# Phase one of a hybrid decoder block: two projections as plain row blocks, a decay matrix from running sums, one joined gate-bias product

**Profiler page.** How to read it: one execution, slowest core, us unless ns; L and a number is a source line. 1 busy time by engine, 2 the same in 40 slices (tenths; PEclk the granted TensorE clock), 3 DMA queues, 4 the chain that set the end, 5 groups by cost and what they waited for, 6 DMA issues and landing times.

```text
span 504.0 us, 7908 instructions; the slowest of 8 cores (492.8 to 504.0 us)
## 1 busy us (share of the span) xinstructions
PE 471.2 (94%) x3089; PEld 337.9 (67%) x3089; DVE 252.5 (50%) x685; ACT 181.4 (36%) x306; POOL 130.9 (26%) x102
## 2 busy tenths in 40 slices
PE   0879999999978999999999999999999989999995
PEld 0768868888866999999877887777357423443331
DVE  1773546758789881258624686348951511000311
ACT  4635646655764423432333322432224300001200
POOL 5521113444675352115541041111300100000000
PEclk9989999999987999999999999999999888888887
DMA  8693325566755133261520801999999999999950
GB/s 214 136 260 118 108 61 148 144 166 173 209 142 150 38 85 85 44 168 42 107 62 3 235 16 27 293 317 340 332 320 323 272 352 323 344 329 313 342 199 21
DMA packets 62630, 92.75 MB, mean 184 GB/s; under 512 B 5505, under 2 KB 46578, under 8 KB 62594
## 3 DMA queue, kind: packets, MB, share of 16 engines
q1 hardware_dynamic: 62594, 92.26, 62.3%
HBM read 91.99 MB, written 0.26 MB: 183 GB/s over the span
## 4 chain that ended last, share of the span: by engine, by line
PE 67%; DVE 13%; issue 12%; SPq 3%; DMA 3%; POOL 1%; ACT 1%; DVEq 0%; POOLq 0%; ACTq 0%
PE ps L1534 21%; PE ps L1576 12%; PE ps L1552 12%; PE ps L1896 6%; PE ps L1713 5%; PE ps L1505 3%; PE ps L1673 2%; PE ps L1621 1%; DMA alog<-in_a_log 1%; DVE ps L1351 1%; PE ps L1683 1%; PE ps L1522 1%; DMA raw<-in_w_in 1%; DVE prod L1361 1%; SPq L717 1%
## 5 line engine op out<-in xcount | busy, mean ns | idle before, releaser
L775 POOL TENSOR_TENSOR w_lo<-raw,w_hi 128x1024 fp32r<-128x1024 f32 x22 | 54.7, 2485 | 71.8 <-ACT w_hi L884 71.8
L1534 PE MATMUL ps<-hl,w_hi 128*128 128x512 f32 x224 | 69.3, 391 | 1.0 <-DVE hl L1135 1.0
L1552 PE MATMUL ps<-w_hi,hl 128*128 128x256 f32 x280 | 52.6, 287 | 0.0
L1159 DVE SCALAR_TENSOR_TENSOR cv<-ps,prm,cv 128x511 f32<-128x511 f32 (+5 forms) x72 | 43.9, 614 | 16.1 <-ACT cv L915 14.0
L1534 PE MATMUL ps<-hl,ext_hi 128*128 128x512 f32 x160 | 49.7, 392 | 0.0
L1534 PEld LDWEIGHTS ps<-hl,w_hi 128*128 128x128 f32 x224 | 41.6, 188 | 10.4 <-issue 1.2
L1552 PEld LDWEIGHTS ps<-w_hi,hl 128*128 128x128 f32 x280 | 43.8, 191 | 0.6 <-issue 0.5
L1534 PE MATMUL ps<-hl,w_lo 128*128 128x512 f32 x112 | 43.7, 390 | 0.0
L1552 PE MATMUL ps<-w_lo,hl 128*128 128x256 f32 x140 | 39.9, 285 | 0.0
L884 ACT ACTIVATE w_hi<-raw 128x1024 fp32r<-128x1024 f32 x25 | 26.5, 1059 | 24.1 <-PE ps L1552 13.2
L1534 PEld LDWEIGHTS ps<-hl,ext_hi 128*128 128x128 f32 x160 | 29.5, 188 | 5.9
(11 more groups left out here) (352 smaller groups left out, 956.7 us busy)
## 6 DMA issues: line engine op xcount, KB each, us to landing
raw<-in_w_in SPq DMA_DIRECT2D x40, 512.0 KB, 5.3
raw_ext<-in_w_in SPq DMA_DIRECT2D x12, 512.0 KB, 6.1
raw_late<-in_w_in SPq DMA_DIRECT2D x8, 512.0 KB, 10.9
raw_head<-in_w_in SPq DMA_DIRECT2D x7, 512.0 KB, 5.2
kv<-in_w_branch_a SPq DMA_DIRECT2D x5, 512.0 KB, 15.1
raw_late<-in_w_gate SPq DMA_DIRECT2D x5, 512.0 KB, 13.5
raw_late<-in_w_up SPq DMA_DIRECT2D x5, 512.0 KB, 19.1
kv<-in_w_down SPq DMA_DIRECT2D x5, 512.0 KB, 17.3
```

The lines of the kernel that those rows point to most:

```text
L775: pool.tensor_tensor(split_of(n, 1), raw_of(n), split_of(n, 0), ALU.subtract)\
L1159: last = dve.scalar_tensor_tensor(out=cv[:, u % 2, tap:n], in0=src[:, 0:n - tap], scalar=prm[:, col:col + 1], in1=cv[:, u % 2, tap:n], op0 ...
L1534: last = pe.matmul(ps[:, bank, :], slot(b, wl, k * P, P), hl[:, k, xl, :], start=(k, n) == (0, 0), stop=(k, n) == (KT - 1, 2))
L1552: last = pe.matmul(dst(at), hl[:, k, xl, t * P:(t + 1) * P], slot(first + s, wl, n * WIDE, WIDE), start=(s, n, m) == (0, 0, 0) and at % 2 ...
```

**Timings so far.**

| | before |
|---|---|
| time, median of 3 runs | 504.55 us (503.2 to 526.1) |
| time of the profiled execution | 505.72 us |
| span of its slowest core (7) | 504.0 us (cores 492.8 to 504.0) |
| granted clock, cores 0 to 5 | 0.977 to 0.983 |
| granted clock, cores 6 and 7 | 0.94 |
| TensorE busy | 471.2 us, 94% |
| VectorE, ScalarE, GpSimd busy | 252.5, 181.4, 130.9 us |
| DMA moved | 92.75 MB, mean 184 GB/s |

**Task.**

```python
proj = h @ w_in            # columns: gq gk gv | gz | ga gb | fq fk fv | ff | fo | mga mgb
qkv = jax.nn.silu(causal_depthwise_conv(jnp.concatenate([gq, gk, gv], axis=-1), conv_w))
g = -jnp.exp(a_log) * jax.nn.softplus(ga + dt_bias)
beta = jax.nn.sigmoid(gb)
# gated delta rule, in chunks of tokens
gc = jnp.cumsum(g, axis=-1)
diff = gc[..., :, None] - gc[..., None, :]
decay = jnp.where(tri, jnp.exp(jnp.where(tri, diff, 0.0)), 0.0)
# forgetting attention
cum = jnp.cumsum(log_f, axis=1)
sc = jnp.einsum('bqhd,bkhd->bhqk', q_i, k) * scale
sc = sc + c_i[..., :, None] - cum_k[:, :, None, :]
o_b = o_b * jax.nn.sigmoid(fo)
```

**Patch.** fq and fo are loaded as 16 row blocks (128 rows of weights, 1024 columns, float32), into buffers of their own, and multiplied as they are with the core's 64 tokens (`h_own`, the sum of the two parts) stationary; their 512 columns of each half go to the two halves of the partitions of one bank. The four steps of fq, then those of fo, stand between the convolutions with gq. The small weights are loaded behind the first blocks, and their product, now 16 matmuls with high and low parts side by side in one stationary block, stands behind the second phase-one item; `fold` adds the parts on the way back. The decay matrix comes from running sums of g, high and low, in a float32r product, with a bfloat16 product that adds the mask; the mask on GpSimd falls away. The two matmuls that add the forget bias become one.

```diff
+    plains, PLAIN = [], ("fq", "fo")
+
+    def plain_item(kind, n, col):
+
+        at = w_in[0].rearrange("(k p) n -> p k n", p=P)
+        plains.extend(at[:, k, col:col + D] for k in range(n * STEP, (n + 1) * STEP))
+        return Item(kind, n, len(plains) - STEP, STEP)
+
+    STEP = 2
+    NSTEP = KT // STEP
+    own_items = [part for n in range(D // WIDE) for part in
+                 (("gq", n, GQ), *[(kind, n % 2 * 2 + s, col) for kind, col in (("fq", FQ), ("fo", FO))[n // 2:n // 2 + 1]
+                                   for s in range(2)])]
     phase1, left = [], list(own_items)
-    TAIL, ALONE_CONVS = 4, 5
+    TAIL, ALONE_CONVS = 2, 5
...
-            kind, k, at = left.pop(0)
-            phase1.append(wide_item(kind, k, (w_in, at)))
-    for kind, k, at in left:
-        phase1.append(wide_item(kind, k, (w_in, at)))
+            phase1.append(own_item(*left.pop(0)))
+    for some in left:
+        phase1.append(own_item(*some))
...
-            wsm = sb("wsm", [P, KT, P])
-            wsm_hi = sb("wsm_hi", [P, KT, P], F32R)
-            wsm_lo = sb("wsm_lo", [P, KT, P], F32R)
-            pad_own = sb("pad_own", [P, 15 * P])
-
-            h_own = sb("h_own", [P, KT, P], F32R)
+            wsm = sb("wsm", [P, KT, LINE])
+            wsm2 = sb("wsm2", [P, KT, 2 * LINE], F32R)
+            fold = sb("fold", [P, LINE])
+            pad_own = sb("pad_own", [P, 32 * P + P - LINE])
+
+            h_own = sb("h_own", [P, KT, OWN])
...
+        def plain_slot(b):
+
+            return (spare[:, 0, :], flat(probs[:, :, :]), flat(pT[:, :, :]), flat(Yn[:, :, :]), flat(Vb[:, :, :]),
+                    nat[:, 1, :])[b % len(plain_loaded)]
+
+        def plain_copy(kind):
+
+            at = PLAIN.index(kind) * T
+            return nat[:, 0, at:at + T]
...
+        SMALL_AT, BACK_AT, GATE_AT, SUMS_AT = 1, 2, 3, 5
...
-        ROWS_AT, DECAY_AT = LAST_CONV - 1, LAST_CONV + 3
+        ROWS_AT, DECAY_AT = LAST_CONV - 4, LAST_CONV + 1
...
+            load(0)
...
-            w_cols = w_in[0].rearrange("(k p) n -> p k n", p=P)
-            sp_.dma_start(wsm[:, :, 0:2 * H], w_cols[:, :, GA:GA + 2 * H]).then_inc(small_loaded, 16)
-            sp_.dma_start(wsm[:, :, 2 * H:32], w_cols[:, :, FF:FF + FH]).then_inc(small_loaded, 16)
...
+            w_cols = w_in[0].rearrange("(k p) n -> p k n", p=P)
+            sp_.dma_start(wsm[:, :, 0:2 * H], w_cols[:, :, GA:GA + 2 * H]).then_inc(wsm_loaded, 16)
+            sp_.dma_start(wsm[:, :, 2 * H:32], w_cols[:, :, FF:FF + FH]).then_inc(wsm_loaded, 16)
...
-            for b in range(BASE_RAW, ALONE + 11):
+            def load_plain(b):
+
+                past(sp_, plain_done, b + 1 - len(plain_loaded))
+                sp_.dma_start(plain_slot(b), plains[b]).then_inc(plain_loaded[b % len(plain_loaded)], 16)
+
+            begun_loads = BASE_RAW
+            for it in phase1:
+                if it.kind not in PLAIN:
+                    upto = ahead_of(it.last) + 1
+                    for b in range(begun_loads, upto):
+                        load(b)
+                    begun_loads = upto
+                else:
+                    for b in range(it.first, it.last + 1):
+                        load_plain(b)
+            for b in range(begun_loads, ALONE + 11):
...
+            def decay_rows(c):
+
+                past(pool, E_exp, c)
+                pool.tensor_tensor(gm[:, :, :], gneg[:, c * C:(c + 1) * C].unsqueeze(1).broadcast_to([P, H, C]),
+                                   heads(head_eye[:, :]), ALU.mult).then_inc(gm_ready, 1)
+
             for i, it in enumerate(phase1):
-                lows(ahead_of(it.last))
                 if i == ROWS_AT:
-                    pool.wait_ge(gate_sums, 2)
-                    pool.tensor_tensor(gm[:, :, :], after[:, :].unsqueeze(1).broadcast_to([P, H, C]),
-                                       heads(g[:, 0:H]), ALU.mult).then_inc(gm_ready, 1)
-
-            def decay_rows(c):
-
-                past(pool, E_exp, c)
-                pool.tensor_tensor(gm[:, :, :], after[:, :].unsqueeze(1).broadcast_to([P, H, C]),
-                                   heads(g[:, c * H:c * H + H]), ALU.mult).then_inc(gm_ready, 1)
-
-            def decay_mask(c):
-
-                pool.wait_ge(E_cut, 4 * c + 4)
-                pool.wait_ge(L_ready, H * (c + 1))
-                pool.tensor_tensor(E[:, :, :], E[:, :, :], low[:, :].unsqueeze(1).broadcast_to([P, H, C]),
-                                   ALU.mult).then_inc(E_masked, 1)
...
-                act.wait_ge(block_done, it.last + 1)
                 bank = bank_of[i]
                 if it.kind == "conv":
+                    act.wait_ge(block_done, it.last + 1)
                     conv_begin(conv_seq["w", i], H + it.n, ps[:, bank, :], kv[:, :, it.n, :], T)
-                else:
-
+                elif it.kind == "gq":
+
+                    act.wait_ge(block_done, it.last + 1)
                     m = own_of[i]
-                    past(act, own_taken, m - 1)
-                    if it.kind == "gq":
-                        act.activation(stg[:, m % 2, :], ps[:, bank, 0:WIDE], ACT.Copy).then_inc(half_copied, 1)
-                    else:
-                        act.activation(stg[UP, m % 2, :], ps[LO, bank, 0:WIDE], ACT.Copy).then_inc(half_copied, 1)
+                    if m > 1:
+                        act.wait_ge(own_turned, turn_of[GQ_AT[m - 2]] + 1)
+                    act.activation(stg[:, m % 2, :], ps[:, bank, 0:WIDE], ACT.Copy).then_inc(half_copied, 1)
                     highs(ahead_of(it.last))
+                elif it.n == NSTEP - 1:
+                    act.wait_ge(plain_done, it.last + 1)
+                    act.activation(plain_copy(it.kind), ps[:, bank, :], ACT.Copy).then_inc(half_copied, 1)
...
-            for xl in range(2):
-                copy(h_own[:, :, xl * OWN:(xl + 1) * OWN], hl[:, :, xl, T - OWN:T].bitcast(F32))\
-                    .then_inc(own_split, 1)
-            dve.wait_ge(small_loaded, 16 * 5)
-            dve.wait_ge(wsm_zero, 1)
-            copy(wsm_hi[:, :, :], wsm[:, :, :]).then_inc(wsm_ready, 1)
+            lows(1)
+            dve.tensor_tensor(h_own[:, :, :], hl[:, :, 0, T - OWN:T].bitcast(F32), hl[:, :, 1, T - OWN:T].bitcast(F32),
+                              ALU.add).then_inc(own_split, 1)
+            dve.wait_ge(wsm_loaded, 16 * 2)
+            copy(wsm2[:, :, 0:LINE], wsm[:, :, :]).then_inc(wsm_ready, 1)
...
+                elif it.kind == "gq":
                     lows(ahead_of(it.last))
                 if i - 1 in turn_of:
                     own_turns(i - 1)
                 if i == BACK_AT:
                     dve.wait_ge(small_back, 1)
+                    dve.wait_ge(small_loaded, 16 * 3)
...
-                    copy(cumn_hi[:, :], cum[:, :]).then_inc(cum_ready, 1)
+                    dve.memset(cumn[:, :].bitcast(F32), 0.0).then_inc(cum_ready, 1)
                     dve.wait_ge(cum_ready, 2)
-                    dve.tensor_tensor(cumn_lo[:, :], cum[:, :], cumn_hi[:, :].bitcast(F32), ALU.subtract)\
+                    copy(cumn[0:FH, :], cum[:, :]).then_inc(cum_ready, 1)
+                    dve.wait_ge(cum_ready, 3)
+                    dve.tensor_tensor(cumn[LINE:LINE + FH, :], cum[:, :], cumn[0:FH, :].bitcast(F32), ALU.subtract)\
                         .then_inc(cum_ready, 1)
-                    dve.wait_ge(cum_ready, 3)
+                    dve.memset(gsum[0:OWN, :].bitcast(F32), 0.0).then_inc(gsum_zero, 1)
+                    dve.memset(gsum[OWN:P, :].bitcast(F32), 1.0).then_inc(gsum_zero, 1)
+                    dve.memset(gneg[0:OWN, :], 1.0).then_inc(gsum_zero, 1)
+                    dve.memset(gneg[OWN:P, :], 0.0).then_inc(gsum_zero, 1)
+                    dve.wait_ge(gsum_zero, 4)
+                    copy(gsum[G_HI, :], ps[G_HI, 4, :]).then_inc(cum_ready, 1)
+                    dve.wait_ge(cum_ready, 5)
+                    dve.tensor_tensor(gsum[G_LO, :], ps[G_HI, 4, :], gsum[G_HI, :].bitcast(F32), ALU.subtract)\
+                        .then_inc(cum_ready, 1)
+                    dve.tensor_scalar(gneg[N_HI, :], gsum[G_HI, :].bitcast(F32), -1.0, None, ALU.mult)\
+                        .then_inc(cum_ready, 1)
+                    dve.wait_ge(cum_ready, 7)
+                    dve.tensor_scalar(gneg[N_LO, :], gsum[G_LO, :].bitcast(F32), -1.0, None, ALU.mult)\
+                        .then_inc(cum_ready, 1)
+                    dve.wait_ge(cum_ready, 8)
...
-                        dve.wait_ge(E_masked, 1)
...
-            def paired(dst, first, lhs):
-
-                for s in range(2):
-                    low_done(pe, first + s)
-                    for n in range(HALF):
-                        for wl in range(2):
-                            last = pe.matmul(dst, lhs(s * HALF + n), slot(first + s, wl, n * WIDE, WIDE),
-                                             start=(s, n, wl) == (0, 0, 0), stop=(s, n, wl) == (1, HALF - 1, 1))
-                    last.then_inc(block_done, 1)
```

(98 more changed lines are left out.)

140 lines of the change are left out of this document (70 added, 70 removed).

**Outcome.** Run time went down by 3.2%.

| | before | after |
|---|---|---|
| time, median | 504.06 us of 4 runs | 487.6 us of 4 runs (487.01 to 487.99) |
| ratio | | 0.9684 (95% interval 0.9648 to 0.9721) |
| time of the profiled execution | 505.72 us | 487.34 us |
| span of its slowest core | 504.0 us (core 7) | 485.6 us (core 3) |
| spans of all cores | 492.8 to 504.0 us | 475.8 to 485.6 us |

The kernel is 16.5 us faster. TensorE's busy time fell by 8.0 us, less than half of that, and this fall too holds time that the low clock had added to matmuls behind a wait. The rest was waiting. In some executions of every kernel some cores run at a lower granted clock and the time is longer (526.1 us once, among the four of the kernel before); the ratios leave the slow ones out.

What follows compares the result with a forecast made beforehand. TensorE was taken to bound phase one. Savings of 10.6 us of work and 11 us of waiting, 21.6 us, less 2 us for new waits, led to a forecast of 485 us, between 474 and 497.

Steps and rivals of the forecast that it cites:

- Waits and clock in phase one: At 25 to 40 and 145 to 165 us, TensorE's idle time and low clock: 14 us, perhaps 11 really won.
- The gate-logit product: In phase one, the small product falls from 7.4 us for 24 matmuls to 3.6 us for 16: 3.8 us less.
- The work of fq and fo: In phase one, fq and fo fall from 15.0 us to some 14 us at full clock: 1 us less.
- All this lies ahead of phase two, or inside its full TensorE stretch: Where the savings lie: 10.6 us of work and 11 us of waiting, all counted in the forecast time.
- 4 us of the decay products: Decay products take 9.2 us; 16 matmuls at 0.23 us are 3.7 us, of which a 4 us gain is counted.
- 1.8 us of the forget bias: The forget bias loses 8 TensorE matmuls at 0.23 us: 1.8 us less.
- I take off 2 us for new waits: An allowance of 2 us against the summed gain, for waits the change might add; no place named.
- The feared queue: Row blocks hold back convolution loads in one in-order queue: 1.5 us lost on each of 16 blocks, about 508 us.

**Why the prediction was right but too large.**

**The main cause.** The kernel is 16.5 us faster, 504.06 to 487.6 us, because TensorE no longer waits for helpers in phase one, and to a smaller part because it has less to do there. Phase two begins 14.3 us earlier (162.7 to 148.4 us, medians of the cores). Put back one after the other, the parts of the change are worth 6.2 us for fq and fo as plain row blocks, 4.3 us for the smaller gate-logit product, and 4.9 us for the order of the beginning, while the preparation of the new decay takes back 0.7 us; these medians add up to 14.7 us. The parts are not independent: with the new decay in place the order of the beginning was worth 6.7 us.

- **Waits and clock in phase one (14 us there, 11 counted as won, less 2 us for new waits): right in kind, and 9 us net were forecast where about 10 came.** TensorE was idle for 3.1 us at 25 to 40 us with a clock of 0.89, and for 4.5 us at 145 to 165 us with clocks of 0.67 and 0.84. The runs give 4.9 us for the order of the beginning and 6.2 us for fq and fo, with the new wait of 2.0 us already taken off, less the 0.7 us. That it is the splitting of weights which had held TensorE back was shown on the kernel before itself. From the end of the gate-logit product to phase two it took 127.1 us. Without the low parts of fq and fo it took 122.8 us, and without high and low parts 120.7 us, with loads, matmuls and order as they were; with fq and fo as plain row blocks it took 120.9 us. So the whole of the 6.2 us is the splitting. The forecast named VectorE and GpSimd as those that are waited for; about 2 us of it were won only when ScalarE's high parts were left out too.
- **The beginning.** With the decay put back in both kernels, putting back the old order of the beginning moved the start of phase two from 147.7 to 152.6 us and the time from 490.4 to 494.7 us. In the old order TensorE stood until 26.6 us, and 16 matmuls took 5.27 us after that wait on one core (3.7 to 5.7 us by the core) instead of 3.70 us. About 1 us of the 4.9 us is that the first convolution block began later, at 18.4 instead of 17.4 us. The Trainium skill, page "TensorE: Matmul & The Clock Gate", section "What's actually happening", says that idle time lowers the granted clock and activity releases it again; the trace agrees, with 0.89 in the window of that wait and 1.00 in the same window where TensorE was never idle.
- **The gate-logit product (3.8 us): the sum came out, but it counts the clock twice.** 7.40 us for 24 matmuls became 3.69 us for 16. At full clock 24 such matmuls take 5.44 us, so 2.0 us of the old 7.40 us were the low clock behind the wait, which the forecast had also charged as 1.7 us of lost clock at 25 to 40 us. Fewer matmuls alone are worth 8 x 0.23 = 1.8 us. In the old place the smaller product ended 4.3 us earlier: its smaller weights were ready 0.8 us sooner, and it took 4.4 us instead of 8.0 us (medians of the cores). That 11 of the 14 us were counted as won made up for the double count, and this was luck.
- **The work of fq and fo (1 us less): nothing.** It is 8 x 1.87 = 15.0 us in both kernels. The old form has 128 matmuls of 256 columns, the new one 32 of 512 plain float32 columns on 64 stationary columns, and they cost the same. The gain lies with the engines that no longer prepare these weights: with the whole change GpSimd's busy time fell by 22.9 us, VectorE's by 22.3 us, ScalarE's by 16.5 us.
- **The failed step: "All this lies ahead of phase two, or inside its full TensorE stretch", for the 4 us of the decay products and 1.8 us of the forget bias.** Put back alone, the two brought the time from 487.6 to 490.4 us, 2.8 us of the 5.8 us, and the median span from 483.8 to 484.7 us. First, the size: the group's busy time of 9.2 us holds overlaps with its neighbours; from one start to the next a chunk's decay took 1.7 us before and takes 0.93 us now, so four chunks give 3.1 us and not 4. Second, the place, which is the larger part: what is saved behind the start of the tail's load stream (the weights of all that follows the delta rule, loaded from 295 us on, soon with the DMA engines busy all the time) does not all reach the end. Between the start of phase two and the first gate product the kernel after is 5.8 us shorter (185.0 to 179.2 us), as much as was forecast, and 4.5 us of it went when the two were put back (183.8 us); but of the 20.1 us won by then 3.6 us were lost again behind it. With the two put back the first gate product came 3.9 us later and the load stream 2.0 us. And 5.3 us of matmuls added to the last chunk left the ends of the six cores near full clock where they had been, at 476.7 to 482.1 us, and put the two cores at a clock of 0.952 about 3.5 us behind such cores of the kernel after. A core near full clock ends with its load stream, waiting for weights; one whose clock sinks in the tail ends with TensorE.
- **"I take off 2 us for new waits": right in size.** ScalarE's copy of the last fo product stands behind an exponential and two table loads of 1.28 us, and TensorE waits 2.0 us for it at 145.5 us. It lies ahead of phase two and is already in the 14.3 us.
- **The feared queue:** row blocks in one in-order queue with the convolution blocks did not hold anything back. No TensorE wait for a row block is in the list; the parts between the convolutions took 1.87 us each without a pause.

The sum was 19.6 us, the gain 16.5 us. Ahead of phase two the terms come to 13.8 us (9 us of waits net, 3.8 and 1 us of work), and 14.3 us were measured. For the decay and the forget bias 5.8 us were forecast, and from the start of phase two to the end only 2.2 us more were won. That is the whole of the shortfall; the forecast of 485 us was 2.6 us too low.

**What to carry to other kernels.**

Where an exact product is made from split weights, count the splitting as a cost of its own: a form that takes TensorE as long (15.0 us in both here) but needs no preparation won 6.2 us, since the helpers had paced TensorE. Before adding up savings along a busy engine, look for the place where a saturated load stream begins; what is saved ahead of it moves that stream and most of it the end, what is saved behind it may only make idle time. Where a group of matmuls stands behind a wait, do not count the low clock both in the group and in the window. Take the price of a group of matmuls from one start to the next, not from its busy time.

**What the runs showed of the hardware.**

The granted clock in the tail differs between pairs of cores, not between whole dies. In the kernel before cores 6 and 7 were at 0.940 over the span and at 0.80 from 400 us on, while cores 4 and 5, on the same die, were at 0.977 and 0.983; with the longer last chunk it was cores 4 and 5 alone. The same matmuls (128*64, 512 columns, plain float32) took 698 ns there (median) and 592 ns on the others, 1.18 times as long. Matmuls of the gate-logit product in the kernel before, core 2, began every 0.43 us at the granted clock of 0.50 behind the wait and every 0.23 us at 1.00, 1.9 times as long. So 1.18 times is neither of the levels of 1.2 and 2.4 GHz but one between them. It followed no idle time: core 3 of the kernel after was busy for 29.7 of the 30 us from 330 to 360 us, at a clock of 1.00, and then had 0.90 from 360 to 370 us and 0.81 from 370 to 380 us. The Trainium skill, page "TensorE: Matmul & The Clock Gate", section "Seeing it yourself", tells of a peak-current limiter that takes a whole die to 13/16 of the clock, 81.2%. The 0.81 of these traces agrees with the ratio; that the whole die sinks is not what they show, and the measurement decides.

The lower clock costs a core less than its ratio says: in the kernel after the four slowed cores ended at 484.4 us and the four others at 479.8 us (means), because a core near full clock waits for weights meanwhile. In the window of 320 to 330 us core 3 of the kernel after shows the stream at its full rate:

```profile
320.00:330.00 10.00, 10.00 (x77) 8.01 (x76) 8.42 (x21) 3.93 (x7) 1.07 (x1) 1.00 0.99 336
```

The Trainium skill, page "HBM Reference", section "Specifications (TRN2)", gives about 358 GB/s for each core of a pair when both load; the 336 GB/s here, with all cores loading and the DMA engines busy for 0.99 of the time, are somewhat under it.
